# Sums of squares of queries and keys: two products of rounded parts for one fp32 product

**Profiler page.** The page is one execution under the profiler, slowest core; times in us unless marked ns, Lnnn a source line. Parts: engine busy times, 40 slices in busy tenths (PEclk is TensorE's granted clock), DMA queues, the critical chain, the costliest instruction groups (busy, mean ns, idle before and its releaser), DMA issues.

```text
span 1676.1 us, 20451 instructions
## 1 busy us (share of the span) xinstructions
PE 1647.1 (98%) x7940; PEld 1307.8 (78%) x7940; DVE 998.8 (60%) x1560; ACT 665.1 (40%) x916; POOL 679.6 (41%) x339
## 2 busy tenths in 40 slices
PE   7999999999999999999999999999999999999999
PEld 5777788877778888888877777787777788888887
DVE  5589869787674545422236898698778645444100
ACT  5445552334443333332244455533443433333221
POOL 3432223233445555554433222223234455555443
PEclk9999999999999999999999999999999999999999
DMA  5532134442223232222224221444422222222223
GB/s 168 130 95 74 63 109 140 138 143 86 85 88 100 89 101 89 100 91 95 91 88 126 86 73 55 119 151 132 145 85 88 88 95 94 95 94 97 90 96 107
DMA packets 56415, 170.93 MB, mean 102 GB/s; under 512 B 5792, under 2 KB 10656, under 8 KB 56320
## 3 DMA queue, kind: packets, MB, share of 16 engines
q1 hardware_dynamic: 55936, 168.88, 31.5%
q0 software_dynamic: 384, 0.75, 0.4%
HBM read 166.24 MB, written 3.38 MB: 101 GB/s over the span
## 4 chain that ended last, share of the span: by engine, by line
PE 92%; DVE 2%; DMA 2%; issue 2%; ACT 1%; POOL 1%; SPq 0%; DVEq 0%; ACTq 0%
PE banks L1117 27%; PE banks L1119 26%; PE banks L1118 26%; PE banks L1207 2%; DMA sb_w_raw<-w_out 2%; PE banks L1186 2%; PE banks L1195 2%; PE banks L1274 2%; PE banks L1261 1%; PE banks L1288 1%; PE banks L1166 1%; PE banks L1245 0%; DVE sb_squares L786 0%; DMA sb_x_stream<-x_t 0%; DVE sb_x_stream L1064 0%
## 5 line engine op out<-in xcount | busy, mean ns | idle before, releaser
L404 POOL TENSOR_TENSOR sb_w_lo<-sb_w_raw,sb_w_hi 128x1024 fp32r<-128x1024 f32 x202 | 490.4, 2428 | 632.6 <-ACT sb_w_hi L497 632.6
L1117 PE MATMUL banks<-sb_h_hi,sb_w_hi 128*128 128x512 f32 x1360 | 558.2, 410 | 13.8 <-POOL sb_w_lo L404 10.2
L497 ACT ACTIVATE sb_w_hi<-sb_w_raw 128x1024 fp32r<-128x1024 f32 x258 | 272.7, 1058 | 671.0 <-PE banks L1119 659.0
L1119 PE MATMUL banks<-sb_h_hi,sb_w_lo 128*128 128x512 f32 x1360 | 537.4, 395 | 0.0
L1118 PE MATMUL banks<-sb_h_lo,sb_w_hi 128*128 128x512 f32 x1360 | 536.9, 395 | 0.0
L1117 PEld LDWEIGHTS banks<-sb_h_hi,sb_w_hi 128*128 128x128 f32 x1360 | 256.5, 189 | 96.6 <-issue 36.7
L1118 PEld LDWEIGHTS banks<-sb_h_lo,sb_w_hi 128*128 128x128 f32 x1360 | 257.0, 189 | 61.8 <-issue 6.9
L1119 PEld LDWEIGHTS banks<-sb_h_hi,sb_w_lo 128*128 128x128 f32 x1360 | 256.5, 189 | 60.1
L1082 DVE TENSOR_TENSOR banks<-banks,sb_rstd 128x512 f32<-128x512 f32 x88 | 61.5, 699 | 144.0 <-PE banks L1119 135.7
L1119 PE MATMUL banks<-sb_ff_hi,sb_w_lo 128*128 128x512 f32 x352 | 138.9, 395 | 0.0
L1118 PE MATMUL banks<-sb_ff_lo,sb_w_hi 128*128 128x512 f32 x352 | 138.9, 395 | 0.0
(11 more groups left out here) (197 smaller groups left out, 2266.3 us busy)
## 6 DMA issues: line engine op xcount, KB each, us to landing
sb_w_raw<-w_in SPq DMA_DIRECT2D x88, 512.0 KB, 3.4
sb_w_raw<-w_up SPq DMA_DIRECT2D x88, 512.0 KB, 3.3
sb_w_raw<-w_out SPq DMA_DIRECT2D x32, 512.0 KB, 3.4
sb_w_raw<-w_down SPq DMA_DIRECT2D x32, 512.0 KB, 3.3
sb_e<-sum_rows SPq DMA_DIRECT2D x16, 512.0 KB, 5.8
sb_bias_t<-bias_rows SPq DMA_DIRECT2D x16, 448.0 KB, 6.1
sb_exp_cs<-sum_rows SPq DMA_DIRECT2D x32, 192.0 KB
sb_w_raw<-w_down SPq DMA_DIRECT2D x16, 384.0 KB, 3.1
```

Of the source, the lines that this page charges most:

```text
L404: g.tensor_tensor(WLO[:, n % 2, :], W[:, n % 2, :], WHI[:, n % 2, :].bitcast(F32), ALU.subtract).then_inc(w_lo.handle, 1)
L497: sc.activation(WHI[:, n % 2, :], W[:, n % 2, :], ACT.Copy).then_inc(w_hi.handle, 1)
L1117: mm(out, whi, hhi, start=start, stop=False)
L1119: return mm(out, wlo, hhi, start=False, stop=stop)
```

**Starting point.**

| what | value |
|---|---|
| time, median of 3 runs | 1676.94 us (1676.67 to 1679.72) |
| the profiled execution's own time | 1677.94 us |
| span of the profiled execution | 1676.1 us |
| granted TensorE clock, mean | 0.998 |
| PE busy | 1647.1 us, 98% of the span |
| DVE busy | 998.8 us, 60% |
| POOL busy | 679.6 us, 41% |
| ACT busy | 665.1 us, 40% |
| the chain that ended last | PE 92%, DVE 2%, DMA 2%, issue 2%, ACT 1%, POOL 1% |

**Reference program.**

```python
def rmsnorm(x, g):
    xf = x.astype(jnp.float32)
    y = xf * lax.rsqrt(jnp.mean(xf * xf, axis=-1, keepdims=True) + EPS)
    return (y * g.astype(jnp.float32)).astype(x.dtype)
...
heads = lambda t: t.reshape(b, s, ATTN_HEADS, HEAD_DIM)
qf = rmsnorm(heads(q), q_g).astype(jnp.float32) * (HEAD_DIM ** -0.5)
kf = rmsnorm(heads(k), k_g).astype(jnp.float32)
...
for i in range(DEPTH):
    h = rmsnorm(x, norm1_g[i])
    u = h @ w_in[i]
    ...
    x = x + jnp.concatenate([a_out, s_out, c_out], axis=-1) @ w_out[i]
    x = x + conv_ffn(rmsnorm(x, norm2_g[i]), ffn_w_up[i], ffn_conv_w[i], ffn_conv_b[i], ffn_w_down[i])
```

**Change tried.** The square of a tile is taken twice by ScalarE, once in fp32 and once rounded to fp32r. GpSimd subtracts the rounded one from the other, right after the rest of the weights that it makes at that place. TensorE multiplies both parts by a rounded copy of the matrix of head ones, the first with the rounded square and the second, after a wait of its own, with the rest, both into the same bank. The two parts have two buffers each. ScalarE makes the rounded copy of the ones once, ahead of the first square.

```diff
--- before.py
+++ after.py
@@ -191,6 +191,7 @@
                 ("mh_at", 0, [P, 4, SEQ], F32R), ("ml_at", 8, [P, 4, SEQ], F32R),
                 ("xc", 16, [P, 8, SEQ], F32), ("bc", 32, [P, 4, SEQ], F32),
                 ("v", 40, [P, QT, ATTN_W], F32), ("qk_sq", 48, [P, 8, SEQ], F32),
+                ("qk_sq_hi", 64, [P, 2, SEQ], F32R), ("qk_sq_lo", 68, [P, 2, SEQ], F32R), ("headones_r", 106, [P, P], F32R),
                 ("probs_t", 48, [P, 4, QT, P], F32), ("scores", 64, [P, 2, SEQ], F32), ("probs", 68, [P, 4, SEQ], F32),
                 ("bias_t", 92, [P, 4, TOEP], F32),
                 ("x_tok", 40, [P, QT, 512], F32), ("s_in", 48, [P, 2, 3, SEQ], F32), ("b_tok", 60, [P, QT, P], F32),
@@ -205,6 +206,7 @@
                 ("onehot", 100, [BUCKETS, REL], F32), ("log_count", 92, [HEADS, REL], F32), ("table", 104, [BUCKETS, HEADS], F32),
                 ("bias_row", 96, [HEADS, REL], F32))
     Q, K, XC, BC, V, QKSQ = (rm[n] for n in ("q_raw", "k_raw", "xc", "bc", "v", "qk_sq"))
+    SQHI, SQLO, HEADONES = (rm[n] for n in ("qk_sq_hi", "qk_sq_lo", "headones_r"))
     PTS, S, PR, BIAS = (rm[n] for n in ("probs_t", "scores", "probs", "bias_t"))
     QHI, QLO, KHI, KLO = (rm[n] for n in ("q_high", "q_low", "k_high", "k_low"))
     XT, SIN, BT, ER, EA, E = (rm[n] for n in ("x_tok", "s_in", "b_tok", "exp_rows", "exp_cs", "e"))
@@ -253,6 +255,7 @@
     x_part, x_added, o2_first = sem("x_part", 8), sem("x_added", 8), sem("o2_first", 8)
     qk_sq, qk_ss, qk_ln, qk_root, qk_norm = (sem(n, 8) for n in ("qk_sq_done", "qk_ss", "qk_ln", "qk_root", "qk_norm"))
     qk_high, qk_low = sem("qk_high", 8), sem("qk_low", 8)
+    qk_sq_hi, qk_sq_lo, headones_done = sem("qk_sq_hi_done", 8), sem("qk_sq_lo_done", 8), sem("headones_done")
     dt_row, r_col = sem("dt_row", 1), sem("r_col", 1)
     xbc_scaled, up_scaled, sca_scaled = sem("xbc_scaled", 12), sem("up_scaled", 2 * FF_T), sem("sca_scaled", 4)
     v_copied = sem("v_copied", 4)
@@ -443,12 +446,20 @@
             pool.wait_ge(*z_done.at(t // 4 + 1))
             g.tensor_tensor(XC[:, t, :], XC[:, t, :], Z[:, t % 4, :], ALU.mult).then_inc(y_comb.handle, 1)
 
+        def square_low(n):
+
+            pool.wait_ge(*qk_sq.at(n + 1))
+            pool.wait_ge(*qk_sq_hi.at(n + 1))
+            g.tensor_tensor(SQLO[:, n % 2, :], QKSQ[:, n, :], SQHI[:, n % 2, :].bitcast(F32), ALU.subtract).then_inc(qk_sq_lo.handle, 1)
+
         w_low(0)
         w_low(1)
         for layer in range(DEPTH):
             now[0] = layer
             for pos in range(POS["sc", 0]):
                 low_after(*CHUNKS[pos])
+                if CHUNKS[pos][0] == "qk":
+                    square_low(CHUNKS[pos][1])
                 if layer == 0 and CHUNKS[pos] == ("qk", 2):
                     pool.wait_ge(bias_row.handle, 2)
                     g.dma_start(scratch[:, :, :], rm["bias_row"][:, :].unsqueeze(1).to_broadcast([HEADS, COPIES, REL]))\
@@ -598,7 +609,11 @@
                 b, k = TILE_BANK["qk", n]
                 high_after("qk", n)
                 act.wait_ge(*evac[b].at(k + 1))
+                if layer == 0 and n == 0:
+                    act.wait_ge(con_landed.handle, 16)
+                    sc.activation(HEADONES[:, :], con["headones"], ACT.Copy).then_inc(headones_done.handle, 1)
                 sc.activation(QKSQ[:, n, :], (Q, K)[n // 4][:, n % 4, :], ACT.Square).then_inc(qk_sq.handle, 1)
+                sc.activation(SQHI[:, n % 2, :], (Q, K)[n // 4][:, n % 4, :], ACT.Square).then_inc(qk_sq_hi.handle, 1)
                 if n >= 1:
                     qk_root_of(n - 1)
                 if n >= 3:
@@ -1158,12 +1173,15 @@
 
         def qk_sum(n):
             b, k = TILE_BANK["qk", n]
-            pe.wait_ge(*qk_sq.at(n + 1))
+            pe.wait_ge(*qk_sq_hi.at(n + 1))
             if n >= 2:
                 pe.wait_ge(*qk_ln.at(n - 1))
             elif n == 0:
                 pe.wait_ge(*root_done.at(1))
-            mm(bank(6 + n % 2), con["headones"], QKSQ[:, n, :], start=True, stop=True).then_inc(qk_ss.handle, 1)
+                pe.wait_ge(headones_done.handle, 1)
+            mm(bank(6 + n % 2), HEADONES[:, :], SQHI[:, n % 2, :], start=True, stop=False)
+            pe.wait_ge(*qk_sq_lo.at(n + 1))
+            mm(bank(6 + n % 2), HEADONES[:, :], SQLO[:, n % 2, :], start=False, stop=True).then_inc(qk_ss.handle, 1)
 
         def values(j):
             s = weights("v", j)
```

**Effect.** The edit hardly moved the run time (+0.27%).

| | before | after |
|---|---|---|
| time, median of 13 runs each | 1677.1 us (1672.6 to 1679.7) | 1681.75 us (1676.8 to 1684.5) |
| ratio, 95% interval | | 1.0027 (1.0019 to 1.0035) |
| profiled execution's own time / span | 1677.94 / 1676.1 us | 1682.68 / 1680.9 us |
| PE busy | 1647.1 us | 1644.3 us |
| POOL busy | 679.6 us | 703.3 us |

The account below looks back on a forecast made before the run. The prediction took TensorE, busy for 98% of the span, as the bound. 5.6 us gained at 14 sums less 2.9 us at the two first sums gave 2.7 us: 1674.2 us, range 1672.2 to 1677.6 us.

Parts of the forecast that it names:

- The price of a sum: On TensorE, each of 16 fp32 sums costs 0.86 us, two fp32r products 0.46 us: 0.40 us gained each.
- So 14 sums gain in full: Steady-state sums: GpSimd's rest is ready at about 38.8 us, TensorE wants it at 39.9 us; 5.6 us gained.
- The two first sums: First sum of each layer lacks slack: tile 2 starts about 1.4 and 1.5 us later, 2.9 us lost.
- The strongest way to the other side: GpSimd also misses steady deadlines: 14 sums lose about 0.2 us each, the first two 3 us each, ending near 1686 us.

**Why the prediction was wrong.**

The changed kernel took 1681.75 us where 1674.2 us were forecast, with a range of 1672.2 to 1677.6 us; the direction was wrong too, and slower by over 0.2% had been given a chance of 0.12. The main cause is a weight load that a 736 KB store of bias rows holds up in the first layer, with a wait of GpSimd's new subtraction behind it: writing one copy of the rows in place of 23 took the changed kernel from 1681.75 to 1676.65 us, and left the kernel before at 1677.6 us. Of the 7.5 us between forecast and time, that is 5.1 us; the sum of the first tile of each layer cost about 3 us more than forecast, and the other sums gained somewhat more.

**The price of a sum: right.** The forecast was that an fp32 sum of squares of 0.86 us becomes two products of rounded (fp32r) parts of 0.23 us each, a gain of 0.40 us. In the two traces a tile with its sum takes 0.37 to 0.41 us less. With the stalls removed (the first sum of each layer as before, one copy of the bias rows) the kernel took 1670.81 us, 6.8 us less than before, where 14 x 0.39 = 5.5 us were due; the interval of its ratio, 0.9944 to 0.9969, holds that at its edge. The Trainium skill, "FP8 and Floating Point Precision", section "TensorE Precision Notes", says that true fp32 goes through the array in four passes; the trace agrees, 0.86 us being 3.7 steps of 0.23 us.

**"So 14 sums gain in full": this step failed.** By the forecast GpSimd has the rest of the square ready before TensorE wants it, at every sum but the first of each layer. It took the slack from one steady tile (rest of the square ready at 38.8 us, wanted at 39.9 us) and gave it to all 14. For 13 of them the rest did come in time, by 0.7 us at the least, as GpSimd's subtraction of the square took up to 1.76 us and not 1.30 us. For the sum of tile 5 in the first layer it did not: GpSimd's list makes the rest of tile 7's weights first, and their load landed at 60.2 us. TensorE waited 1.5 us for ScalarE's rounded square, which stands behind the same load, and 2.7 us for the rest, and then ran at half clock (1.2 in place of 2.4 GHz); from tile 6 to tile 8 the kernel fell back by 5.96 us. The kernel before had this load late as well, landing at 55.7 us with 0.6 us to spare until tile 7. The change used this up in three ways: the first stall and GpSimd's new work put the store back by 4.1 us (1.9 us of it were left with the first sums as before), TensorE's tiles came closer together, and a sum that had needed ScalarE alone now stood behind the same load on GpSimd, 1.8 us further down. Issuing the store one tile sooner, with all work kept, gave 1676.67 us. Keeping the store and taking only the first sums as before gave 1678.79 us against 1678.32 us of the kernel before, with the load still late: the first stall alone did not make it so. The profile of before had the warning in it: ScalarE idle for 5.63 us until the DMA of these weights landed.

**The two first sums: the mechanism was right and the size was not.** The forecast was that, at the sum of tile 0 of each layer, GpSimd's subtraction behind the rest of tile 2's weights costs 1.4 and 1.5 us. TensorE did wait 1.4 and 2.0 us. But its granted clock then went from 2.4 to 1.2 GHz for about 3.4 us, some 1.6 us more each time. The forecast had no term for that. The lag grew by 2.79 and 3.20 us, 6.0 us in all, not 2.9 us. Taking these two sums as one fp32 product again was worth 5.8 us (1676.65 to 1670.81 us, both with one copy of the bias rows); taking them in two products but four blocks into tile 2 was worth 4.5 us, so the wait is the cost and not the work. The Trainium skill, "TensorE: Matmul & The Clock Gate", section "HAM oscillation", tells of a kernel whose waits of 3 to 5 us for a DMA lower the clock each time, so that the work behind them starts slow. The traces agree on the slow start, and show it behind shorter waits, of 1.4 and 2.0 us. They also show that it is not certain: after a wait of 1.36 us in the first layer, in a run with one copy of the bias rows, the clock stayed at 2.4 GHz.

**The strongest way to the other side** was named as GpSimd missing the deadline at every steady sum. That did not happen; it missed one steady sum, at which TensorE stood for 4.2 us.

**What went back the other way.** From the first layer's ninth tile to the second layer's second the lag of the changed kernel fell by 3.10 us: 0.80 us by sums, about 1.6 us because a stretch of half clock at 400 us in the trace of before is not in that of after. I tried nothing that fixes where such stretches fall, so what this item is worth over many runs stays open.

**What to carry to other kernels.**

A product that is cheaper on the bottleneck engine but waits for one more engine inherits every wait of that engine's list. Check the margin at each instance, above all where a list stands behind a DMA, and not in one steady tile. Look in the profile of before for idle time "until DMA" that costs nothing yet: 0.6 us of margin was all that hid a store of 736 KB. Price a stall of TensorE at its length and up to 1.7 us more for the lower clock behind it (an estimate: half of the 3.4 us or so that the clock stayed low here), or let the engine do some other work first, as the sum four blocks later did.

**What the runs showed of the hardware.**

A 512 KB weight load lands in 3.4 us when alone. One issued behind the 736 KB bias store landed about a microsecond after the store: 18.3, 18.7, 18.4 and 18.1 us after the store's issue in four traces, by ScalarE's first read, though it was itself issued 6.5, 4.9, 4.8 and 7.8 us behind the store (taken from the end of the subtraction that frees its buffer). The store itself took 16.7 to 17.3 us to land. The Trainium skill, "DMA: Bandwidth & Descriptors", section "Queues, rings and completion order", says that each DMA engine takes turns between its queues; the traces agree in that load and store are under way together (from 46 to 52 us of the changed kernel the store's queue moved 0.32 MB and the load's 0.26 MB), and no run here separates turns from the cost of each packet.

TensorE's granted clock fell to 0.50 after waits as short as 1.4 and 2.0 us (29.1 to 32.4 us and 865.4 to 868.6 us), which I had not expected. With the store issued one tile sooner it fell after a wait of 1.38 us, and in one run, with one copy of the bias rows, it did not fall after 1.36 us.
